# Chunk preparation of the RWKV half: written out, the head of the next pair between the two directions, a second set of buffers

## The diff under test

The loops over the four head pairs are written out in Python. `sg`, `a`, `kd`, `kk` and `nrm` get a second buffer each, in the eight slots of `mixT`, and `lr` a second one of its own. The low-rank products alternate between banks 0-1 and 2-3; norm and bonus sums use banks 4-5, the gate banks 6-7. ScalarE and TensorE do the front of pair `hp + 1` (keys, squares, low-rank products, sigmoids, norm) after the first direction's exponentials of pair `hp`; ScalarE does the inverse root behind the second direction's. VectorE floors the next pair's norm ahead of the second staging, and finishes the bonus of pair `hp - 1` behind the first sums of pair `hp`. The parameters are read in place instead of copied for each pair. The diff leaves out the lines taken away below TensorE's part (they are those printed above):

```diff
--- before.py
+++ after.py
@@ -416,212 +416,276 @@
...
-def prepare_chunks(nc, ps, feat, consts, low_rank, params, chunks, gates):
+def prepare_chunks(nc, ps, feat, mixT, consts, low_rank, params, chunks, gates):
 
     ones = consts["ones"]
     with ExitStack() as ctx:
         sb, sem = allocator(nc, ctx, "pc_"), Semaphores(nc, ctx, "pc_")
-        lr = sb("lr", [P, 5, P])
-        par_all = sb("par_all", [P, HP, NPAR])
-        par = sb("par", [P, NPAR + 1])
-        reset = sb("reset", [P, SEQ])
-        sg = [sb(f"sg{d}", [P, SEQ]) for d in range(2)]
-        a = [sb(f"a{d}", [P, SEQ]) for d in range(2)]
-        kd = [sb(f"kd{d}", [P, SEQ]) for d in range(2)]
-        kk = sb("kk", [P, SEQ])
-        nrm = sb("nrm", [P, SEQ])
-        cs = sb("cs", [P, SEQ])
-        X = sb("X", [P, SEQ])
-        Y = sb("Y", [P, SEQ])
-        E = sb("E", [P, SEQ])
+        lr = [sb(f"lr{b}", [P, 5, P]) for b in range(2)]
+        par = sb("par", [P, HP, NPAR])
+        kac = sb("kac", [P, HP])
+        reset = sb("reset", [P, SEQ])[:]
+        def beside(name, n):
+            return [sb(name, [P, SEQ])[:], mixT[:, n, :]]
+        sg = list(zip(*(beside(f"sg{d}", d) for d in range(2))))
+        a = list(zip(*(beside(f"a{d}", 2 + d) for d in range(2))))
+        kd = list(zip(*(beside(f"kd{d}", 4 + d) for d in range(2))))
+        kk = beside("kk", 6)
+        nrm = beside("nrm", 7)
+        cs, X, Y, E = (sb(n, [P, SEQ])[:] for n in ("cs", "X", "Y", "E"))
...
         def _(pe):
...
+            def low_ranks(hp):
+                pe.wait_ge(lr_in[hp % 2], seen(16 * (hp // 2) + 16))
                 for x in range(4):
+                    n = 4 * hp + x
+                    after(pe, sigs, n - 1)
                     for h in range(2):
...
+                        last = pe.matmul(ps[:, (2 * (n % 2) + h) * HALF:(2 * (n % 2) + h + 1) * HALF],
+                                         lr[hp % 2][:, x, :],
                                          feat[:, 12 * SEQ + h * HALF:12 * SEQ + (h + 1) * HALF],
                                          start=True, stop=True)
                     last.then_inc(ranks, 1)
+            def norms(hp):
                 pe.wait_ge(squared, seen(hp + 1))
...
+                after(pe, bonus_read, hp - 1)
                 for h in range(2):
...
+                    last = pe.matmul(ps[:, (4 + h) * HALF:(5 + h) * HALF], ones[:],
+                                     nrm[hp % 2][:, h * HALF:(h + 1) * HALF], start=True, stop=True)
                 last.then_inc(summed, 1)
+            def out_gate(hp):
+                after(pe, bonus_out, hp)
                 for h in range(2):
...
+                    last = pe.matmul(ps[:, (6 + h) * HALF:(7 + h) * HALF], lr[hp % 2][:, 4, :],
                                      feat[:, 13 * SEQ + h * HALF:13 * SEQ + (h + 1) * HALF],
                                      start=True, stop=True)
                 last.then_inc(g_prod, 1)
+            def bonus(hp):
                 pe.wait_ge(bonus_in, seen(hp + 1))
+                pe.wait_ge(floored, seen(min(hp + 2, HP)))
                 for h in range(2):
...
+                    last = pe.matmul(ps[:, (4 + h) * HALF:(5 + h) * HALF], ones[:],
+                                     kd[hp % 2][0][:, h * HALF:(h + 1) * HALF], start=True, stop=True)
                 last.then_inc(bonus_sum, 1)
+            low_ranks(0)
+            norms(0)
+            out_gate(0)
+            for hp in range(HP):
+                if hp + 1 < HP:
+                    low_ranks(hp + 1)
+                    norms(hp + 1)
+                bonus(hp)
+                if hp + 1 < HP:
+                    out_gate(hp + 1)
...
         def _(act):
...
+            def front(hp):
+                b = hp % 2
+                after(act, bonus_in, hp - 1)
+                act.activation(kk[b], slot(4, hp), ACT.Copy, scale=of(hp, KKS)).then_inc(keyed, 1)
                 act.wait_ge(keyed, seen(hp + 1))
...
+                act.activation(nrm[b], kk[b], ACT.Square).then_inc(squared, 1)
+                for x, (to, col) in enumerate(((sg[b][0], W0F), (sg[b][1], W0B), (a[b][0], A0F), (a[b][1], A0B))):
+                    n = 4 * hp + x
+                    act.wait_ge(ranks, seen(n + 1))
+                    act.activation(to, ps[:, 2 * (n % 2) * HALF:(2 * (n % 2) + 2) * HALF], ACT.Sigmoid,
+                                   bias=of(hp, col)).then_inc(sigs, 1)
+                after(act, bonus_sum, hp - 1)
                 for d in range(2):
...
+                    act.wait_ge(sigs, seen(4 * hp + 3 + d))
+                    act.activation(kd[b][d], a[b][d], ACT.Identity, scale=of(hp, KA), bias=kac[:, hp:hp + 1]
+                                   ).then_inc(kd_made, 1)
+            def root(hp):
+                b = hp % 2
                 act.wait_ge(floored, seen(hp + 1))
...
+                act.activation(nrm[b], nrm[b], ACT.Ln).then_inc(logged, 1)
                 act.wait_ge(logged, seen(hp + 1))
...
+                act.activation(nrm[b], nrm[b], ACT.Exp, scale=-0.5).then_inc(rooted, 1)
+            def decays(hp, d):
+                act.wait_ge(gate_in, seen(2 * hp + d + 1))
+                act.activation(gates[:, d, hp, :], nxt[:, d, :], ACT.Exp, scale=-DECAY).then_inc(gated, 1)
+                act.wait_ge(xy, seen(2 * hp + d + 1))
+                if d == 0:
+                    act.activation(E, X, ACT.Exp, scale=DECAY).then_inc(exps, 1)
+                    act.wait_ge(exps, seen(6 * hp + 1))
+                    act.activation(X, X, ACT.Exp, scale=-DECAY).then_inc(exps, 1)
+                    act.activation(Y, Y, ACT.Exp, scale=-DECAY).then_inc(exps, 1)
+                else:
+                    act.activation(E, Y, ACT.Exp, scale=-DECAY).then_inc(exps, 1)
+                    act.wait_ge(exps, seen(6 * hp + 4))
+                    act.activation(Y, Y, ACT.Exp, scale=DECAY).then_inc(exps, 1)
+                    act.activation(X, X, ACT.Exp, scale=DECAY).then_inc(exps, 1)
+            def keep_gate(hp):
                 act.wait_ge(g_prod, seen(hp + 1))
                 act.wait_ge(bonus_in, seen(hp + 1))
...
+                act.activation(slot(0, hp), ps[:, 6 * HALF:8 * HALF], ACT.Copy, scale=of(hp, LNG)).then_inc(g_out, 1)
+            act.wait_ge(written, seen(1))
+            front(0)
+            root(0)
+            for hp in range(HP):
+                decays(hp, 0)
+                if hp + 1 < HP:
+                    front(hp + 1)
+                decays(hp, 1)
+                if hp + 1 < HP:
+                    root(hp + 1)
+                keep_gate(hp)
         @block.vector
         def _(dve):
...
             n = [0]
...
+            def link(ins):
+                n[0] += 1
+                ins.then_inc(links, 1)
+                dve.wait_ge(links, seen(n[0]))
+            def floor(hp):
                 dve.wait_ge(summed, seen(hp + 1))
...
+                dve.tensor_scalar(nrm[hp % 2], ps[:, 4 * HALF:6 * HALF], 1e-24, None, ALU.max).then_inc(floored, 1)
+            def unit_key(hp):
                 dve.wait_ge(rooted, seen(hp + 1))
...
+                link(dve.tensor_tensor(kk[hp % 2], kk[hp % 2], nrm[hp % 2], ALU.mult))
+            def sums_of(hp, d):
+                b = hp % 2
+                dve.wait_ge(sigs, seen(4 * hp + d + 1))
+                link(dve.tensor_tensor_scan(cs, reset, sg[b][d], 0.0, ALU.mult, ALU.add))
+                link(dve.tensor_scalar(half[:], by_chunk(cs)[:, :, CH - 1], 0.5, None, ALU.mult))
+                after(dve, gated, 2 * hp + d)
+                a0, edge = (0, NC - 1) if d == 0 else (1, 0)
+                dve.tensor_tensor(nxt[:, d, a0:a0 + NC - 1], half[:, 0:NC - 1], half[:, 1:NC], ALU.add)
+                dve.tensor_copy(nxt[:, d, edge:edge + 1], half[:, edge:edge + 1]).then_inc(gate_in, 1)
+                link(dve.tensor_tensor(by_chunk(X), by_chunk(cs), half[:].unsqueeze(2).broadcast_to([P, NC, CH]),
+                                       ALU.subtract))
+                dve.tensor_tensor(Y, X, sg[b][d], ALU.subtract).then_inc(xy, 1)
+            def keys_of(hp, d):
+                b = hp % 2
+                dve.wait_ge(kd_made, seen(2 * hp + d + 1))
+                link(dve.tensor_tensor(kd[b][d], kd[b][d], slot(4, hp), ALU.mult))
+                link(dve.tensor_tensor(a[b][d], a[b][d], kk[b], ALU.mult))
+            def stage(hp, d):
+                b = hp % 2
+                eA, eR = (Y, X) if d == 0 else (X, Y)
+                dve.wait_ge(exps, seen(6 * hp + 3 * d + 3))
+                after(dve, stored[d], 32 * hp)
+                dve.scalar_tensor_tensor(st[d][:, :, 1, :], by_chunk(kk[b]), -1.0, by_chunk(eA),
+                                         ALU.mult, ALU.mult).then_inc(staged[d], 1)
+                dve.tensor_tensor(st[d][:, :, 0, :], by_chunk(slot(0, hp)), by_chunk(eR), ALU.mult
+                                  ).then_inc(staged[d], 1)
```

(156 more changed lines are left out.)

7 lines of the change are left out of this document (removed).

## The program it belongs to

```python
w_log = -jax.nn.softplus(-(w0 + jnp.einsum('bsdr,drc->bsdc', jnp.tanh(wd), w2))) - 0.5
decay = jnp.exp(-jnp.exp(w_log))
a = jax.nn.sigmoid(a0 + jnp.einsum('bsdr,drc->bsdc', ad, a2))
g = jax.nn.sigmoid(gd) @ g2
kk = heads(k * k_k)
kk = kk * lax.rsqrt(jnp.maximum(jnp.sum(jnp.square(kk), -1, keepdims=True), 1e-24))
k_dir = k[:, :, None, :] * (1.0 + (a - 1.0) * k_a)
y = (wkv7_scan(rh, decay[:, :, 0], k_dir[:, :, 0], vh, kk, a[:, :, 0], False)
     + wkv7_scan(rh, decay[:, :, 1], k_dir[:, :, 1], vh, kk, a[:, :, 1], True))
k_mean = heads(0.5 * (k_dir[:, :, 0] + k_dir[:, :, 1]))
bonus = jnp.sum(rh * k_mean * r_k, -1, keepdims=True) * vh
return (group_norm(y) * lnx_g + lnx_b + bonus) * g
```

## The kernel as it stood

| | |
|---|---|
| median of 3 runs | 4448.77 us (4447.69 to 4451.12) |
| profiled execution | 4446.07 us, its span 4444.0 us |
| VectorE, TensorE, ScalarE busy over the span | 57%, 80%, 29% |
| `prepare_chunks` | about 529 to 757 us |
| `run_chunks` | about 757 to 1640 us |
| table loads of ScalarE in `prepare_chunks` | 3 a pair, 1283 ns each |

### Profiler output for the unedited kernel

The page is one execution under the profiler, slowest core; times in us unless marked ns, Lnnn a source line. Parts: engine busy times, 40 slices in busy tenths (PEclk is TensorE's granted clock), DMA queues, the critical chain, the costliest instruction groups (busy, mean ns, idle before and its releaser), DMA issues.

```text
span 4444.0 us, 49780 instructions
## 1 busy us (share of the span) xinstructions
PE 3537.5 (80%) x13404; PEld 2048.8 (46%) x13404; DVE 2545.6 (57%) x5449; ACT 1279.0 (29%) x3616; POOL 1359.3 (31%) x1238
## 2 busy tenths in 40 slices
PE   8986521799999988987887887887887887887776
PEld 3434310799999954443333433433433433433322
DVE  2215455344444437867667667667667667667544
ACT  0004442223223221322232332332332333333222
POOL 0000001000000000454454454454454454454553
PEclk9987765799999989999999999999999999999999
DMA  2110023211112043999999999999999999999997
GB/s 77 38 43 10 13 100 103 64 36 47 33 33 50 1 189 123 408 417 394 388 421 409 381 421 415 377 421 419 372 421 421 371 421 420 368 421 421 398 421 329
DMA packets 266997, 1179.53 MB, mean 265 GB/s; under 512 B 88896, under 2 KB 126400, under 8 KB 134080
## 3 DMA queue, kind: packets, MB, share of 16 engines
q0 software_dynamic: 147456, 1073.81, 58.4%
q1 hardware_dynamic: 119488, 105.08, 7.4%
HBM read 1147.87 MB, written 30.93 MB: 265 GB/s over the span
## 4 chain that ended last, share of the span: by engine, by line
DVE 19%; DMA 17%; PE 14%; issue 10%; ACT 2%; POOL 2%; DVEq 1%; ACTq 0%; POOLq 0%; SPq 0%
DMA mixT<-in_uv,ex_picks 12%; PE ps L1308 8%; DVE ex_more L1562 5%; DMA ex_more<-in_uv,ex_picks 5%; DVE mixT L1562 3%; PE ps L1262 3%; PE ps L1242 2%; POOL mixT L1171 1%; DVE ex_hot L1537 1%; DVE ex_hot L1540 1%; DVE ex_row L1542 1%; DVE ex_sc L1500 1%; DVE ex_i L1506 1%; DVE ex_at L1506 1%; DVE ex_at L1494 1%
## 5 line engine op out<-in xcount | busy, mean ns | idle before, releaser
L1308 PE MATMUL ps<-ex_more,ex_diag 128*128 128x512 f32 x2048 | 939.7, 602 | 217.7 <-ACT ex_diag L1404 217.6
L1308 PE MATMUL ps<-mixT,ex_diag 128*128 128x512 f32 x2048 | 943.8, 604 | 210.8 <-ACT ex_diag L1404 210.6
L1171 POOL DMA_INDIRECT mixT<-in_uv,ex_picks x512 | 620.1, 1211 | 776.4 <-PE ps L1308 690.9
L1562 DVE CUSTOM_DVE_ANT_0 mixT<-mixT,ex_hc 128x1024 f32<-128x1024 f32 x512 | 617.5, 1225 | 394.8 <-DMA mixT<-in_uv,ex_picks 369.6
L1562 DVE CUSTOM_DVE_ANT_0 ex_more<-ex_more,ex_hc 128x1024 f32<-128x1024 f32 x512 | 617.0, 1225 | 339.5 <-DMA ex_more<-in_uv,ex_picks 311.8
L1171 POOL DMA_INDIRECT ex_more<-in_uv,ex_picks x512 | 617.3, 1206 | 587.7 <-PE ps L1308 467.0
L1308 PEld LDWEIGHTS ps<-mixT,ex_diag 128*128 128x128 f32 x2048 | 377.2, 191 | 717.5 <-issue 373.3
L1308 PEld LDWEIGHTS ps<-ex_more,ex_diag 128*128 128x128 f32 x2048 | 370.4, 191 | 703.7 <-issue 370.0
L1396 ACT ACTIVATE ex_act_z<-ex_z 128x2 f32<-128x2 f32 x512 | 104.1, 203 | 1417.4 <-DVE ex_z L1562 1417.1
L1404 ACT ACTIVATE ex_diag<-ident,ex_wt 128x128 f32<-128x128 f32 x1024 | 346.8, 385 | 0.0
L169 PE MATMUL ps<-xT,pr_w 128*128 128x512 f32 x640 | 276.5, 595 | 18.4 <-DMA pr_w<-in_w_tiles 18.4
(11 more groups left out here) (260 smaller groups left out, 3771.7 us busy)
## 6 DMA issues: line engine op xcount, KB each, us to landing
chunks<-pc_st SPq DMA_DIRECT2D x16, 1280.0 KB, 6.7
rc_dia<-chunks SPq DMA_DIRECT2D x256, 64.0 KB, 2.4
rc_stk<-chunks SPq DMA_DIRECT2D x32, 384.0 KB, 3.8
pr_w<-in_w_tiles SPq DMA_DIRECT2D x20, 512.0 KB, 3.3
feat<-in_wq SPq DMA_DIRECT2D x8, 1024.0 KB, 11.9
mixT<-in_uv,ex_picks POOLq DMA_INDIRECT x512, 11.6
ex_more<-in_uv,ex_picks POOLq DMA_INDIRECT x512, 12.1
xT<-in_x_t SPq DMA_DIRECT2D x2, 2048.0 KB, 9.6
```

Of the source, the lines that this page charges most:

```text
L1171: pool.indirect_dma_start(out=slot[j], out_offset=None, in_=uv, in_offset=bass.IndirectOffsetOnAxis(ap=picks[b][:, j:j + 1], axis=0),).the ...
L1308: last = pe.matmul(ps[:, m * HALF:(m + 1) * HALF], diag[:, j, :], slot[j][:, D + m * HALF:D + (m + 1) * HALF], start=False, stop=False)
L1562: dve.tensor_tensor_reduce(slot[j][:, 0:D], slot[j][:, 0:D], hc[:], 1.0, 0.0, ALU.mult, ALU.add, z[:, j:j + 1]).then_inc(dotted, 1)
```

## Measured

The edit saved 1.7% of the run time.

| | before | after |
|---|---|---|
| median of 4 runs | 4449.59 us (4447.69 to 4451.12) | 4374.67 us (4373.73 to 4375.40) |
| profiled execution, its span | 4446.07 us, 4444.0 us | 4375.28 us, 4373.5 us |

The ratio is 0.9834, 95% interval 0.9822 to 0.9845: 74.9 us less by the medians, 2.3 us under the lower edge of the range forecast.

What follows compares the result with a forecast made beforehand. No engine was full in chunk preparation; VectorE's own chain plus its waits set each pair. Ending that stage at 695 instead of 757 us gains 62 us: 4448.8 - 62 = about 4387 us, range 4377 to 4400 us.

Steps and rivals of the forecast that it cites:

- the waits for the norm, the inverse root and the bonus: Chunk preparation, head of each pair: VectorE waits of 55.5, 15.2 and 15.5 us over four pairs, expected to be mostly filled.
- one wait comes back at the second direction's staging: Chunk preparation: ScalarE must end the next pair's front before those exponentials, costing VectorE about 4 us in three pairs.
- 17.5 us of ScalarE against 13.6 us of VectorE work: Second staging: ScalarE's 13 us front plus 4.5 us of exponentials and table load, beside 13.6 us of VectorE work.
- the bonus product is still waited for once: Chunk preparation: VectorE's wait for the bonus matmul was to stay a single time, 4 us.
- the gain of the stage reaches the end: Following stages begin behind the preparation's end and do the same work, so the 62 us come off the total.
- the way to a slower kernel: Scan stage behind the preparation: about 7% less clock gives back 62 us or more, ending about 4455 us; slower 0.01.
- The sum: End of chunk preparation: 545.4 + 4 x 33.3 + 3 x 4 + 4 = 695 us, where it ended at 757.
- 4 x 33.3 us: Chunk preparation: VectorE's own chain without waits, about 33.5 us a pair, entered as 33.3 us for four pairs.
- stretch to 13 us: ScalarE's front, about 10.5 us of work, lengthened to about 13 us by low-rank matmuls alternating between two PSUM places.

## Review

### Why the prediction was right in its mechanism and wrong in a size

**The cause.** The kernel became 74.9 us faster (4449.59 to 4374.67 us) because VectorE, which holds the longest chain of the preparation of chunks, no longer waits for the head of each pair of heads. Behind the first floor operation (VectorE's lower bound on the norm's sum, which opens the stage's long chain) it waited 78.8 us over the four pairs (norm 55.5 - 13.8 for the first, inverse root 15.2, bonus 15.5, exponentials 6.4) and now waits 14.8 us (10.9 and 3.9): 64 us of the 70.6 us by which the stage got shorter. Its own chain got 5.3 us shorter, 133.1 to 127.8 us, and began 1.3 us sooner. With every engine back in the order of before, but both sets of buffers kept, the kernel took 4426.33 us: 51.7 us of the gain are the order, which needs the second set to stand on. Of these the front between the two directions brings 35.8 us (4426.33 to 4390.57, with the bonus finished at once) and the bonus put off brings 15.9 us (11.3 us of it the wait for the bonus product). The second set of buffers brings 18.6 us: in the old order with one set, the kernel took 4444.94 us. The loops written out, parameters read in place and new places in PSUM bring 3.7 us together, within what the runs scatter (these runs had the kernel before at 4448.62 us, so that the parts add up to 74 us).

**Right.** That the waits for the norm, the inverse root and the bonus go; that one wait comes back at the second direction's staging, where 12 us were forecast (4 us in three pairs) and 10.9 us measured, 0.8 us of it in the last pair, which has no front behind it. It is set by the length of ScalarE's front (the next pair's keys, sigmoids and key scales): with the two key scales moved behind the exponentials it fell to 4.3 us. The size is in part luck. The prediction set 17.5 us of ScalarE against 13.6 us of VectorE work beside it. Measured from the end of the first direction's exponentials, it was 18.1 against 14.2 us in the first pair, and 19.8 and 19.3 against 16.5 us in the next two, where ScalarE took about 2 us longer and VectorE had the bonus put off (2.5 us) to do meanwhile. The two misses nearly cancel. That the bonus product is still waited for once, 4 us forecast, 3.9 measured. That the gain of the stage reaches the end: 70.6 us in the stage, 70.5 us between the spans, and the scan stage behind it kept its clock of 0.95, so the way to a slower kernel didn't come.

**Wrong.** The sum ended the stage at 695 us and it ended at 686.6. The step that failed is its term "4 x 33.3 us" for VectorE's own chain, which was too big. Measured, from the first floor operation at 544.05 us: 686.62 - 544.05 - 14.8 of waits = 127.8 us, 31.9 us a pair. Against 133.2 us that is 5.4 us of the 8. The 33.3 us are what a pair took in the kernel before (133.1 / 4), as if every operation would keep its duration there. But one product in three of the four pairs took 2.06 us instead of 1.22, because GpSimd's copy ran beside it; with that copy held back in the kernel before, all took 1.22 us and the stage got 2.5 us shorter. In the new order the copies fall into waits or beside other operations, and none of VectorE's is stretched. Another 1.5 us are the two parameter operations between the pairs with the gaps around them, 0.5 us three times, which the change takes away. The last 1.3 us or so are shorter gaps: where a wait is gone, the next operation follows with less of a gap, or begins up to 0.1 us before the end of the one ahead. The rest of the 8 us: the first floor operation starts 1.3 us sooner, and the waits that come back are 1.2 us smaller.

With a stage of 70.6 us less, 4378 us would have been forecast, inside the range. The other 3 to 4 us are between runs: the profiled execution of the kernel before took 4446.07 us, 3.5 us under its median, and that of the changed one 0.6 us over its own. No trace shows where those lie, and this stays open. A range with 10 us below the middle left no room for both.

**A detail of the reason for the wait that came back** was only half right. The front was said to stretch to 13 us because two low-rank matmuls of 0.75 us for each sigmoid alternate between two places in PSUM. The rows of the kernel before show four such matmuls for each sigmoid (64 for 16), and the three fronts took 13.6, 15.4 and 14.9 us in the kernel after. In the first front the two places are seen: the third sigmoid waits 2.87 us for products that began only when the first had read its place. In the second TensorE came late for another reason. Timelines of TensorE and ScalarE, kernel after:

```profile
587.61 3.78 PE L511 MATMUL ps<-feat,pc_lr 128*128 128x512 f32 x4 [5.10 <-DVE feat L666]
591.18 7.70 PE L494 MATMUL ps<-feat,pc_lr 128*128 128x512 f32 x16
```

```profile
588.04 1.06 ACT L551 ACTIVATE pc_nrm<-pc_kk 128x1024 f32<-128x1024 f32 x1
589.11 1.28 ACT L555 ACT_TABLE_LOAD   x1
593.77 1.11 ACT L555 ACTIVATE pc_sg<-ps,pc_par 128x1024 f32<-128x1024 f32 x1 [3.37 <-PE ps L494]
```

The gate product stands ahead of the low-rank products in TensorE's queue, and it waits for the bonus put off; so the first sigmoid waits 3.37 us. With the bonus finished at once, this wait was gone, and the third sigmoid of the second front waited 2.87 us instead. Besides, TensorE was slow there. Three stretches of the kernel after, with the granted clock in the column PEclk: the first pair's gate product, the products that the third sigmoid of the first front waits for, and the gate product above:

```profile
core 0: us, PE busy (x) PEld busy (x) DVE busy (x) ACT busy (x) POOL busy (x), PEclk, DMA share, GB/s
543.80:545.60 1.80, 1.80 (x6) 0.84 (x5) 1.55 (x2) 1.80 (x2) 0.00 (x0) 1.00 0.00 0
558.00:561.90 3.90, 3.83 (x5) 1.76 (x6) 3.80 (x6) 1.03 (x3) 0.00 (x0) 0.51 0.57 210
587.70:591.20 3.50, 3.50 (x5) 1.44 (x6) 3.43 (x4) 2.65 (x3) 0.00 (x0) 0.50 0.02 5
```

At a granted clock of 1.00 (the level of 2.4 GHz) the gate product took 1.88 us; behind an idle time of 5.10 us, at 0.50 (1.2 GHz), it took 3.78 us. The products of the first front, behind 8.99 us of idle time, ran at 0.51. By these two durations about 1.9 of the 3.37 us are the clock, an estimate; another order of TensorE wasn't tried.

### What to carry to other kernels

Where the engine with the longest chain idles at the head of each round, write its waits down one by one; here a reordering gave back 64 of 78.8 us, which is their sum less two waits that stayed: one that the helper's new, longer stretch brings (10.9 us) and the last bonus product's (3.9 us). Both kinds can be read from the trace. Second buffers alone let a helper start earlier but only as far as its place in its own queue allows: here they gave 18.6 us of 74, the order 51.7. When a chain is carried over into a forecast, take each operation's shortest duration, not the mean, take off what the change deletes, and ask what ran beside the long ones.

### What the hardware showed that wasn't expected

A copy of GpSimd (128x1024 f32 from SBUF to SBUF, 1.04 us alone) stretched the VectorE operation beside it by up to 0.86 us: a product from 1.22 to 2.06 us in the kernel before, a scan from 2.29 to 3.15 us with the bonus finished at once. Both read two tiles of SBUF. Where VectorE read only one tile of SBUF beside PSUM, it wasn't stretched. From the timeline of GpSimd and that of VectorE, kernel after:

```profile
619.62 1.53 POOL L542 COPY pc_st<-feat 128x1024 f32<-128x1024 f32 x1 [15.82 <-DMA chunks<-pc_st]
```

```profile
619.03 1.22 DVE L618 TENSOR_TENSOR pc_kk<-pc_kk,pc_nrm 128x1024 f32<-128x1024 f32 x1
620.28 1.22 DVE L662 SCALAR_TENSOR_TENSOR feat<-ps,feat 128x1024 f32<-128x1024 f32 x1
```

Here VectorE was first, with a product of two SBUF tiles, and the copy became longer (1.53 us); the operation that followed, with one input in PSUM, kept its 1.22 us beside it.

The Trainium skill, page "SBUF — State Buffer", section "Who interferes with whom", states that a VectorE instruction with two SBUF inputs contends with a GpSimd instruction that reads SBUF, that one with at most one SBUF input doesn't (outside the two-port modes), and that whoever starts first makes the other block. These durations agree with it.

A change of ScalarE's function set cost about 1.3 us and no more in the preparation of chunks, in all seven traces, wherever the activation behind it had nothing else to wait for. In the first front of the changed kernel the load starts right at the end of the square (554.54 + 1.06), and the sigmoids right behind the load:

```profile
554.54 1.06 ACT L551 ACTIVATE mixT<-mixT 128x1024 f32<-128x1024 f32 x1
555.62 1.28 ACT L555 ACT_TABLE_LOAD   x1
556.91 2.12 ACT L555 ACTIVATE mixT<-ps,pc_par 128x1024 f32<-128x1024 f32 x2
```

The Trainium skill, page "ScalarE: Activation LUTs", section "What ACT_TABLE_LOAD costs", states about 2.66 us for each switch, the drain included; with 1.28 us from end to start here, the measurement decides for this kernel.
